# Tail operands at 64 modulo 128 bytes, tail weights at 0, and lower halves written in four pieces

### Which function is being tuned?

```python
h = rms_norm(x, g_mix)
# four groups of attention heads, each with its own projection and attention
(aq, ak, av, bq, bk, bv, ccq, cckv, ckr, dq, dk, dv, dfl) = jnp.split(h @ w_in, offs, axis=-1)
...
x = x + jnp.concatenate([oa, ob, oc, od], axis=-1) @ w_out
x = x + jnp.square(jax.nn.relu(rms_norm(x, g_mlp) @ w_up)) @ w_down      # 2048 -> 8192 -> 2048
x = x + (ple.astype(x.dtype) @ w_ple) * jax.nn.sigmoid(rms_norm(x, g_ple) @ w_ple_gate)
```

### What does the change do?

Every tile of operands now begins at 64 modulo 128 bytes, and the tiles of weights begin at 0. For this 64 bytes are put in ahead of the ring and again behind `whi`, `wlo` is moved down by 64 bytes, and `arena`/`hlo` and the group of `hlast` and `pleh` are placed directly behind `whi`, ahead of the small tiles. Counted from the first tile, `x`, `hhi`, `xhi`, `xlo`, `ring`, `whi` and `wlo` lay at 0 modulo 128 before, `hlo` at 64, `hlast`, `pleh` and `plel` at 32; the operands `xw` and `xv` of the input projection lay at 0, like its weights. GpSimd writes each lower half of the tail in four instructions of 256 columns (`LO_COLS`) instead of one of 1024; the semaphore still rises once, after the last.

```diff
-        top = [nc.sbuf_base + (-nc.sbuf_base) % 64]
+        top = [nc.sbuf_base + (64 - nc.sbuf_base) % 128]
...
-        wlo = sb("wlo", [128, RING, 1024], f32r, top[0] - 4 * RING * 1024)
+        wlo = sb("wlo", [128, RING, 1024], f32r, top[0] - 4 * RING * 1024 - 64)
...
+        top[0] += 64
         at = top[0]
         ring = sb("ring", [128, RING, 1024])
         rlo = sb("rlo", [128, RING, 1024], f32r, at)
         whi = sb("whi", [128, RING, 1024], f32r)
+        top[0] += 64
+        at = top[0]
+        arena = sb("arena", [128, KB * TOK])
+        hlo = sb("hlo", [128, KB, TOK], f32r, at)
...
+        hlast = sb("hlast", [128, 4, TOK], f32r, at)
...
+        pleh = sb("pleh", [128, 2, TOK], f32r)
+        plel = sb("plel", [128, 2, TOK], f32r)
         table = sb("table", [128, T_END])
...
                 def lower_half(u4, s):
                     hold(hi_ready, l * HL + N_WU + RING * u4 + s + 1)
-                    nc.gpsimd.tensor_tensor(wlo[:, s, :], ring[:, s, :], whi[:, s, :].bitcast(f32), ALU.subtract)\
-                        .then_inc(lo_ready, 1)
+                    for c in range(0, 1024, LO_COLS):
+                        last = nc.gpsimd.tensor_tensor(wlo[:, s, c:c + LO_COLS], ring[:, s, c:c + LO_COLS],
+                                                       whi[:, s, c:c + LO_COLS].bitcast(f32), ALU.subtract)
+                    last.then_inc(lo_ready, 1)
```

More of the change, by code:

```diff
@@ L113, in build @@
         whi = sb("whi", [128, RING, 1024], f32r)
+        top[0] += 64
+        at = top[0]
+        arena = sb("arena", [128, KB * TOK])
+        hlo = sb("hlo", [128, KB, TOK], f32r, at)
+        proj_d = arena[:, 0:3 * 1544].rearrange("p (t n) -> p t n", t=3)
+        plout = arena[:, :].rearrange("p (b n) -> p b n", b=KB)
+        at = top[0]
+        proj_ac = sb("proj_ac", [128, 3, 768], at=at)
+        hlast = sb("hlast", [128, 4, TOK], f32r, at)
+        t0 = sb("t0", [128, 2, TOK])
+        t1 = sb("t1", [128, 2, TOK])
+        pleh = sb("pleh", [128, 2, TOK], f32r)
+        plel = sb("plel", [128, 2, TOK], f32r)
         table = sb("table", [128, T_END])
@@ L118, in build @@
         eps = sb("eps", [128, 1])
[L119 to L123, removed]
         otok = sb("otok", [128, 3, 256])
@@ L141, in build @@
         acc = sb("acc", [128, TOK + 64])
[L142 to L148, removed]
         cqT_pad = cqT[:, 3 * TOK:]
```

### Where does the old version spend its time?

One profiled execution on the slowest core, in us unless ns is written; L12 is line 12 of the kernel. 1 busy time (PEld: TensorE's weight loads), 2 busy tenths in 40 slices (PEclk: granted clock), 3 DMA queues, 4 the chain that ended last, 5 costly groups with the idle time before them and its releaser, 6 DMA issues.

```text
span 3642.0 us, 58666 instructions
## 1 busy us (share of the span) xinstructions
PE 3403.4 (93%) x20676; PEld 3061.5 (84%) x20676; DVE 1429.3 (39%) x2287; ACT 1124.0 (31%) x1614; POOL 1900.3 (52%) x1189
## 2 busy tenths in 40 slices
PE   7998988899999999999979998888999999999988
PEld 5776755599999999998967776556999999999988
DVE  5334544474042240425362344344830513304263
ACT  2333322233333333332333332222333333333322
POOL 4554200077667676677565551001776676766764
PEclk9999988899999999999989999889999999999999
DMA  5333412144444444444343333122444444444433
GB/s 164 102 112 104 119 51 73 46 150 151 145 145 153 143 151 151 139 153 143 117 133 107 113 93 111 54 71 74 140 152 142 149 152 140 151 141 148 151 121 122
DMA packets 295722, 453.09 MB, mean 124 GB/s; under 512 B 36336, under 2 KB 111344, under 8 KB 294832
## 3 DMA queue, kind: packets, MB, share of 16 engines
q1 hardware_dynamic: 295328, 448.66, 39.0%
q0 software_dynamic: 144, 0.87, 0.1%
HBM read 435.54 MB, written 14.06 MB: 123 GB/s over the span
## 4 chain that ended last, share of the span: by engine, by line
PE 83%; DVE 8%; issue 4%; ACT 2%; DMA 1%; SPq 1%; POOL 0%; DVEq 0%; ACTq 0%; POOLq 0%
PE ps L687 19%; PE ps L686 19%; PE ps L685 18%; PE ps L783 4%; PE ps L746 4%; PE ps L749 4%; PE ps L771 4%; PE ps L748 3%; PE ps L852 1%; DMA ring<-in_w_in 1%; DVE ssq L1346 1%; PE ps L821 1%; ACT prob L1115 1%; PE ps L887 1%; PE ps L856 1%
## 5 line engine op out<-in xcount | busy, mean ns | idle before, releaser
L649 POOL TENSOR_TENSOR wlo<-ring,whi 128x1024 fp32r<-128x1024 f32 x600 | 1479.7, 2468 | 1310.8 <-ACT whi L1100 1310.8
L1100 ACT ACTIVATE whi<-ring 128x1024 fp32r<-128x1024 f32 x600 | 635.1, 1060 | 1418.7 <-PE ps L687 1414.5
L685 PE MATMUL ps<-xhi,wlo 128*128 128x320 f32 x2560 | 802.5, 313 | 23.9 <-issue 13.5
L686 PE MATMUL ps<-xlo,whi 128*128 128x320 f32 x2560 | 797.6, 312 | 0.0
L687 PE MATMUL ps<-xhi,whi 128*128 128x320 f32 x2560 | 797.0, 311 | 0.0
L687 PE MATMUL ps<-hhi,whi 128*128 128x320 f32 x2176 | 673.1, 309 | 0.0
L685 PE MATMUL ps<-hhi,wlo 128*128 128x320 f32 x2176 | 660.9, 304 | 0.0
L686 PE MATMUL ps<-hlo,whi 128*128 128x320 f32 x2048 | 629.9, 308 | 0.0
L636 POOL TENSOR_TENSOR rlo<-ring,whi 128x256 fp32r<-128x256 f32 (+2 forms) x576 | 416.8, 758 | 387.2 <-ACT whi L1084 387.0
L685 PEld LDWEIGHTS ps<-xhi,wlo 128*128 128x128 f32 x2560 | 486.5, 190 | 29.3 <-issue 27.6
L686 PEld LDWEIGHTS ps<-xlo,whi 128*128 128x128 f32 x2560 | 486.6, 190 | 1.0 <-issue 0.4
(11 more groups left out here) (240 smaller groups left out, 3284.5 us busy)
## 6 DMA issues: line engine op xcount, KB each, us to landing
ring<-in_w_up SPq DMA_DIRECT2D x256, 512.0 KB, 3.6
ring<-in_w_down SPq DMA_DIRECT2D x256, 512.0 KB, 3.5
ring<-in_w_in SPq DMA_DIRECT2D x120, 512.0 KB, 3.5
ring<-in_w_out SPq DMA_DIRECT2D x64, 512.0 KB, 3.9
ring<-in_w_ple_gate SPq DMA_DIRECT2D x64, 512.0 KB, 3.5
xsave<-x SPq DMA_DIRECT2D x8, 640.0 KB, 7.3
x<-xsave SPq DMA_DIRECT2D x8, 640.0 KB, 4.9
ring<-in_w_in SPq DMA_DIRECT2D x16, 288.0 KB, 2.8
```

The lines of the kernel that those rows point to most:

```text
L649: nc.gpsimd.tensor_tensor(wlo[:, s, :], ring[:, s, :], whi[:, s, :].bitcast(f32), ALU.subtract)\
L685: mm(out, lo[:, k, cols], xh, start=start, stop=False)
L686: mm(out, hi[:, k, cols], xl, start=False, stop=False)
L1100: A(whi[:, s, :], ring[:, s, :], ACT.Copy).then_inc(hi_ready, 1)
```

### What were the times without the change?

| what | before |
|---|---|
| time, median of 3 runs | 3640.94 us (3637.8 to 3648.24) |
| the profiled execution: time, span | 3643.79 us, 3642.0 us |
| busy: TensorE products, weight loads | 93%, 84% |
| busy: VectorE, ScalarE, GpSimd | 39%, 31%, 52% |
| chain that ended last, share of TensorE | 83% |
| the same, lines 685, 686, 687 alone | 18%, 19%, 19% |
| triples with `xhi`, as recorded | 2560 |
| triples with `hhi`, as recorded | 2176, of them 2048 with `hlo` |
| idle before `xhi`,`wlo` products, whole span | 23.9 us |

### What did the forecast say?

The prediction took TensorE, working without gaps in the tail, as the bound. Shorter products save 54 us in up projection and gate and 30 us in down projection, 84 in all, taken as 80: 3560 us, range 3530 to 3655.

### What happened to the run time?

Change in run time: -0.44%.

| | before | after |
|---|---|---|
| time, median | 3641.9 us (16 runs) | 3624.14 us (16 runs) |
| lowest to highest | 3631.42 to 3650.04 us | 3616.77 to 3637.43 us |
| ratio | | 0.9956, 95% interval 0.9944 to 0.9969 |
| the profiled execution: time, span | 3643.79, 3642.0 us | 3637.43, 3635.6 us |

The change saves 0.44%, about 18 us, where 2.2% was forecast. The profiled execution of after is the slowest of its 16: its tail began 9.8 us later, and its first output projection took 39.9 us instead of 33.5, at a granted clock of 0.87. So the two traces are compared by stage. A stage runs from the start of its first product to the start of its last (768 in each projection); a halt is from the start of the last product of a down projection to the first of the up projection behind it.

A forecast was written before the change was run, and what follows sets the result against it.

The forecast's parts named there:

- GpSimd's four pieces: GpSimd's tail writes: four of 256 columns take 3.1 us against 2468 ns for one; GpSimd still keeps up, though barely.
- VectorE isn't on the path: In the tail, VectorE can slip in between GpSimd's pieces, but this was given no time since VectorE isn't on the path.
- The 7 ns a product: Tail products whose moving operand begins 64 bytes off its weights save about 7 ns: up and gate 54 us, down 30.
- The way to a slower time that the prediction named: Saving needs a moving operand differing from the one before; the change loses 2176 times 7 ns, 3655 us; slower 0.17.
- TensorE sets the time of the tail: In output projection's last part, MLP and gated embedding, TensorE works without gaps; all savings lie on the chain ending last.

### Why was the prediction wrong?

**The main cause of the 18 us was taken for a cost.** The prediction had GpSimd's four pieces at 3.1 us a unit of weights (128 x 1024 words) and expected TensorE to wait at most a little longer after a gap. The pieces do take 4 x 792 ns = 3.2 us and GpSimd does keep up, but they bring all of the gain: alone, on the old layout, they take the kernel from 3641.87 to 3611.83 us (ratio 0.9923, 0.9895 to 0.9952), and the layout alone leaves it at 3642.43 us (1.0003, 0.9985 to 1.002). In the trace of the pieces alone the gain lies in TensorE's halts at the ends of loop turns (8.7 us over six), in the up projections behind these halts (7.5 us) and in the gate projections (8.1 us over two).

The halts: at the end of a turn of the MLP loop, of which each layer has four, TensorE stops after the last product of the down projection, for 3.44 to 3.95 us before and 1.86 to 2.55 us after. At each of these twelve halts a packet of 16 KB of instructions comes in, and TensorE goes on 3.3 us or more behind its beginning. Before, the packet came in the last half microsecond of a 512 KB weight load that was issued 2.72 us ahead of the last product; after, the lower half is reported later, that load is issued 2.43 us ahead, and the packet comes with its first bytes, some 1.8 us earlier. The same holds at all 42 halts of the seven kernels traced: where the load was issued 2.72 us or more ahead (the old kernel, the layout alone, two tiles moved by 128 bytes) the packet came in the last 0.6 us of the load's bytes or at their end, and the halt took 3.10 to 3.98 us; where it was issued 2.54 us or less ahead, the packet came within 0.6 us of the load's first bytes and the halt took 1.86 to 3.01 us. The delay of the load was tried by itself: with GpSimd's single write kept and 64 spare columns behind it, ahead of its report, the load was issued 2.44 us ahead and the halts fell to 1.93 to 2.64 us; the kernel's time, 3633.88 us (0.9983, 0.9965 to 1.0002), is not clear of the noise. That the packet queues behind the load is an inference from where it stands in the DMA view; no run took the load away.

The page "Runtime: NRT & Kernel Launch" of the Trainium skill, section "Instruction fetch mechanics", says that instructions come by DMA in blocks of 16 KiB and that a taken branch out of the window stalls until its target is fetched. The trace fits this: 184 instruction packets carried 3.01 MB, 16 KB each, and one of them begins ahead of every start of TensorE at a new turn. Which instructions a packet holds the trace doesn't show.

**The halt's second price was not seen.** Around the end of one halt of before the granted clock was 0.65 over 4 us, and TensorE, after 3.6 us without a product, went on at 0.27 us a product, the lower of the two levels (1.2 GHz); around the end of a shorter one of after it was 1.00. The six up projections behind the halts took 17.1 us less in all after the change, of which the shorter products explain 6 x 0.82 = 4.9. With the pieces alone three of the six still show the lower clock (114.77 to 114.79 against 113.24 to 113.25 us). The halt's length alone doesn't decide it: the clock fell at a halt of 2.30 us with the pieces alone, and stayed up at one of 3.73 us with the layout alone.

**"VectorE isn't on the path" missed the gate.** In the gate projection VectorE splits `x` into `xhi` and `xlo` just ahead of TensorE. Its timeline before (pairs of instructions, then the squares):

```profile
1711.98 3.23 DVE L1299 SCALAR_TENSOR_TENSOR xlo<-x,gains,xhi 128x320 fp32r<-128x320 f32 x2
...
1715.83 3.17 DVE L1299 SCALAR_TENSOR_TENSOR xlo<-x,gains,xhi 128x320 fp32r<-128x320 f32 x2
1718.93 5.48 DVE L1258 TENSOR_TENSOR hid<-x 128x5120 f32<-128x5120 f32 x1
```

and after:

```profile
1718.94 1.87 DVE L1303 SCALAR_TENSOR_TENSOR xlo<-x,gains,xhi 128x320 fp32r<-128x320 f32 x2
...
1722.41 1.86 DVE L1303 SCALAR_TENSOR_TENSOR xlo<-x,gains,xhi 128x320 fp32r<-128x320 f32 x2
1724.19 6.03 DVE L1262 TENSOR_TENSOR hid<-x 128x5120 f32<-128x5120 f32 x1
```

TensorE's timeline before shows what it waits for in that stage:

```profile
1700.03 0.38 PE L685 MATMUL ps<-xhi,wlo 128*128 128x320 f32 x1 [0.76 <-DVE xlo L1299]
1715.35 0.38 PE L685 MATMUL ps<-xhi,wlo 128*128 128x320 f32 x1 [0.65 <-DVE xlo L1299]
1733.42 1.40 PE L729 MATMUL ps<-acc,ones 128*128 128x320 f32 x2 [10.52 <-DVE acc L1290]
```

and after:

```profile
1739.28 1.41 PE L733 MATMUL ps<-acc,ones 128*128 128x320 f32 x2 [9.45 <-DVE acc L1294]
```

The gate fell from 127.92 and 128.68 to 124.56 and 124.59 us; with the layout alone it took 127.64 and 127.92. With GpSimd's work made longer but not cut it took 129.19 and 129.28 us: here the cutting counts. The tile view (minimum, median and maximum ns) shows the wait in the up projections too, where it is hidden, before:

```profile
L1258 DVE TENSOR_TENSOR hhi<-t x128: 2176/2189/2599, 798.7 to 3380.1; 128x320 fp32r<-128x320 f32 x128
```

and after:

```profile
L1262 DVE TENSOR_TENSOR hhi<-t x128: 508/516/924, 814.8 to 3374.1; 128x320 fp32r<-128x320 f32 x128
```

The Trainium skill's page "SBUF — State Buffer", section "SBUF: two separate sides", has VectorE and GpSimd share a pair of ports, held for a whole instruction by whoever starts first, when VectorE's instruction has two inputs in SBUF. The trace agrees: the squares that write `hhi` have two such inputs, and their 2189 ns shrink to 516 ns once GpSimd's instruction is 0.8 instead of 2.4 us long.

**The 7 ns a product, the term of 84 us, was the failed step.** The prediction took it that a product saves 7 ns when its moving operand begins 64 bytes off its weights. It was read from one tile, `hlo`, and extended to all. Measured, the up projection gains 0.82 us on 768 products (1.1 ns each) and the down projection loses 1.68 us (2.2 ns each): over the eight of each, -6.6 and +13.5 us, where -54 (with the gate) and -30 had been forecast. The way to a slower time that the prediction named, that what saves is a moving operand lying otherwise than the one before it, was near on the loss (15 us forecast, 13.5 measured), but isn't the rule either: with every lower operand moved 64 bytes off the upper one, on the new layout, the down projection took 111.92 us, between the 110.8 of before and the 112.5 of the change, and the up projection 113.17 us, without any gain. Moving `xlo` and `hlo` by 128 bytes on the old layout changed nothing (110.81 and 113.17 us). So places within 128 bytes matter, and which of operand, weights and their order sets a product's time stays open; in one turn of the loop the same tiles, 64 bytes apart, even gave 114.20 us down and 112.21 us up.

**What held.** TensorE sets the time of the tail (all products from the last part of the output projection on) and GpSimd keeps up. The direction was right by luck: the layout, which was to bring all of the gain, brings none alone, and the pieces, counted as a cost, bring it. By the stages' sums, some 22 us of shorter halts and restored clock (9.7 + 17.1 - 4.9) and 7.5 us of gate stand against a layout that costs about 7 us (13.5 lost down, 6.6 gained up).

### What carries over to other kernels?

One favourable tile in a trace is a coincidence of several relations until a second one shows the same; ask what else is different there before multiplying it by thousands. A loop's end is a stage of its own: lay the weight loads, the instruction packets and the first product of the next turn side by side, and add the clock behind the halt to its price. An engine that keeps up can still set the time by when it reports, and by how long it holds what another needs.

### What did the runs show that was not expected?

A product of 320 columns took 146.5 or 145.4 ns on average in the up projection (before and after), and 144.5 or 146.7 ns in the down projection, by where the tiles lay, though shapes and order were the same. And 0.28 us of delay in issuing a load of 512 KB (from 2.72 to 2.44 us ahead of the loop's last product, with GpSimd's write uncut) shortened TensorE's halt by 1.4 us on average (22.6 to 14.1 us over six).
